# Second layer: the recurrent part placed between tiles of the pool projection, gate units placed among the decay levels, head norms taken token by token

## The edit

`pool_out` moves in the stream of weights from ahead of `zgb` to behind it. The first three `zgb` units now stand in front of levels 4, 5 and 6. The last `zgb` unit is cut in two: one tile ahead of the key transposes, one behind them. The eight tiles of `pool_out` stand among state updates and heads: two after the first four updates, two after the other four, and one at each of four places among heads and head norms. The pool branch's high and low parts (`PH_hi`, `PH_lo`) get memory of their own, behind the first layer's last norm. The heads' norms are taken with tokens on partitions: VectorE multiplies a head by gain and gate straight from PSUM, the sums of squares are columns of a 128x16 tile, root and reciprocal act on these few elements, and TensorE transposes them back, broadcast over 128 rows, for one more product.

```diff
@@ -73,7 +73,7 @@
 STREAM = [...
-          ("zq", 1), ("zv", 2), ("za", 2), ("zr", 2), ("zga", 4), ("pool_out", 2), ("zgb", 4),
+          ("zq", 1), ("zv", 2), ("za", 2), ("zr", 2), ("zga", 4), ("zgb", 4), ("pool_out", 2),
@@ -268,8 +270,8 @@
         H2_lo = place("H2_lo", [P, KT, TOK], F32R, R + KT * TOK * 4)
         GA = place("GA", [P, KT, S], F32, R + 33 * K)
         GB = place("GB", [P, KT, S], F32, R + 49 * K)
-        PH_hi = place("PH_hi", [P, 4, S], F32R, R + 49 * K)
-        PH_lo = place("PH_lo", [P, 4, S], F32R, R + 57 * K)
+        PH_hi = place("PH_hi", [P, 4, S], F32R, R + 108 * K)
+        PH_lo = place("PH_lo", [P, 4, S], F32R, R + 116 * K)
         b2 = [R + 65 * K]
 
         def second(name, shape, dtype=F32):
@@ -310,7 +312,8 @@
         ST = [place("ST0", [P, 8, P], F32, t_at), place("ST1", [P, 8, P], F32, std_at)]
         OG = place("OG", [P, 4, S], F32, k2_at)
         OG_sq = place("OG_sq", [P, 4, S], F32, sq_at)
-        OG_std = place("OG_std", [P, 4, S], F32, aa_at)
+        og_std = place("og_std", [P, 4 * TT], F32, og_at)
+        og_rstd = place("og_rstd", [P, 4 * TT], F32, og_at + 16 * TT)
         OG_hi = place("OG_hi", [P, 4, S], F32R, v2_at)
         OG_lo = place("OG_lo", [P, 4, S], F32R, s2_at)
         ffo = place("ffo", [P, 2, S], F32, R + 96 * K)
@@ -1165,10 +1168,11 @@
             for c in range(2):
                 dense_tiles(U0["zr"] + c, "zr", 2 * c, S, HT, zfree("r"))
 
+            pe.wait_ge(std_ready, NORMS.index("fin1") + 1)
             for g in range(4):
                 pe.wait_ge(pool_ready, g + 1)
                 pe.wait_ge(lmask_in, 32)
-                o = tile((ph_lo_ready, g + 1))
+                o = marks.tile = bank[4 + g]
                 mark(pe.matmul(o[:, :], pmix[:, g, :], AA[:, g, META:TOK], start=True, stop=True), ("pmix", g))
 
             def level(l):
@@ -1191,14 +1195,15 @@
             for i in range(4):
                 dense_tiles(U0["zga"] + i, "zga", 2 * i, S, HT, zfree("ga"))
                 level(i)
-            for i in range(2):
+            for i in range(3):
+                dense_tiles(U0["zgb"] + i, "zgb", 2 * i, S, HT, zfree("gb"))
+                level(4 + i)
+
+            def pooled(i, first, count):
                 dense_tiles(U0["pool_out"] + i, "pool_out", 4 * i, S, [PH_hi, PH_lo],
-                            lambda m: (ya_ready, m + 1), kt=4, ready=(ph_lo_ready, 0), count=4)
-                level(4 + i)
-            dense_tiles(U0["zgb"], "zgb", 0, S, HT, zfree("gb"))
-            level(LEVELS)
-            dense_tiles(U0["zgb"] + 1, "zgb", 2, S, HT, zfree("gb"))
-
+                            lambda m: (ya_ready, m + 1), kt=4, ready=(ph_lo_ready, 0), first=first, count=count)
+
+            dense_tiles(U0["zgb"] + 3, "zgb", 6, S, HT, zfree("gb"), count=1)
             pe.wait_ge(kd_ready, 2)
             for j in range(2):
                 o = tile((kdt_ready, j + 1))
@@ -1213,8 +1218,10 @@
                 ins = pe.transpose(o[0:META, hp * P:(hp + 1) * P], KD[:, hp, 0:META], ident[:, :])
             mark(ins, "kdm")
 
+            dense_tiles(U0["zgb"] + 3, "zgb", 6, S, HT, zfree("gb"), first=1)
             pe.wait_ge(kdt_ready, 3)
-            for c in range(-1, 7):
+
+            def update(c):
                 o = tile((st_ready, 4 * (c + 1) + 4))
                 r = slice(0, META) if c < 0 else slice((c % 2) * CHUNK, (c % 2 + 1) * CHUNK)
                 for hp in range(2):
@@ -1222,25 +1229,59 @@
                     vv = VMT[r, hp * 256:(hp + 1) * 256] if c < 0 else v2[r, c // 2, hp * 256:(hp + 1) * 256]
                     ins = pe.matmul(o[:, hp * 256:(hp + 1) * 256], kk, vv, start=True, stop=True)
                 mark(ins, ("u", c))
+            def heads(hs):
+                for h in hs:
+                    r = slice((h % 2) * LK, (h % 2 + 1) * LK)
+                    o = tile((og_n_ready, OGN[f"s{h}"]))
+                    for cp in range(TT):
+                        pe.matmul(o[:, cp * P:(cp + 1) * P], v2[:, cp, h * P:(h + 1) * P],
+                                  S2[:, h % 2, 2 * cp + h // 2, :], start=(cp == 0), stop=False)
+                    pe.wait_ge(st_ready, 32)
+                    for c in range(8):
+                        ins = pe.matmul(o[:, c * CHUNK:(c + 1) * CHUNK], ST[h // 2][r, c, :],
+                                        QE[r, h // 2, c * CHUNK:(c + 1) * CHUNK], start=False, stop=(c == 7))
+                    mark(ins, ("o", h))
+
+            def head_sums(hs):
+                if hs[0]:
+                    pe.wait_ge(og_std_ready, hs[0])
+                for h in hs:
+                    pe.wait_ge(og_sq_ready, h + 1)
+                    for tt in range(TT):
+                        ins = pe.matmul(bank[4][:, h * TT + tt:h * TT + tt + 1], OG_sq[:, h, tt * P:(tt + 1) * P],
+                                        ones[:, 0:1], start=True, stop=True)
+                    marks.tile = bank[4]
+                    mark(ins, ("og_ss", h))
+
+            def head_roots(hs):
+                for h in hs:
+                    pe.wait_ge(og_n_ready, OGN[f"r{h}"])
+                    if h == 3:
+                        pe.wait_ge(og_n_ready, OGN["n0"])
+                    o = marks.tile = bank[5 + h % 3]
+                    for tt in range(TT):
+                        ins = pe.transpose(o[:, tt * P:(tt + 1) * P],
+                                           og_rstd[:, h * TT + tt:h * TT + tt + 1].broadcast_to([P, P]), ident[:, :])
+                    mark(ins, ("og_r", h))
+
+            for c in range(-1, 3):
+                update(c)
+            pooled(0, 0, 2)
+            for c in range(3, 7):
+                update(c)
+            pooled(0, 2, 4)
             pe.wait_ge(s_ready, 4 * (LEVELS + 1))
             pe.wait_ge(qe_ready, 1)
-            for h in range(4):
-                r = slice((h % 2) * LK, (h % 2 + 1) * LK)
-                o = tile((z_copied, Z[f"o{h}"]))
-                for cp in range(TT):
-                    pe.matmul(o[:, cp * P:(cp + 1) * P], v2[:, cp, h * P:(h + 1) * P],
-                              S2[:, h % 2, 2 * cp + h // 2, :], start=(cp == 0), stop=False)
-                pe.wait_ge(st_ready, 32)
-                for c in range(8):
-                    ins = pe.matmul(o[:, c * CHUNK:(c + 1) * CHUNK], ST[h // 2][r, c, :],
-                                    QE[r, h // 2, c * CHUNK:(c + 1) * CHUNK], start=False, stop=(c == 7))
-                mark(ins, ("o", h))
-            for h in range(4):
-                pe.wait_ge(og_sq_ready, h + 1)
-                marks.tile = bank[4 + h]
-                mark(pe.matmul(bank[4 + h][:, :], ones[:, :], OG_sq[:, h, :], start=True, stop=True), ("og_ss", h))
-            for i in range(2, 4):
-                dense_tiles(U0["zgb"] + i, "zgb", 2 * i, S, HT, zfree("gb"))
+            heads((0, 1))
+            pooled(1, 0, 1)
+            head_sums((0, 1))
+            heads((2, 3))
+            pooled(1, 1, 2)
+            head_roots((0, 1))
+            head_sums((2, 3))
+            pooled(1, 2, 3)
+            head_roots((2, 3))
+            pooled(1, 3, 4)
             for i in range(2):
                 dense_tiles(U0["gla_out"] + i, "gla_out", 4 * i, S, [OG_hi, OG_lo],
                             lambda m: (y2_ready, m + 1), kt=4, ready=(og_lo_ready, 0), count=4)
@@ -1628,6 +1669,7 @@
                 for m in (2 * c, 2 * c + 1):
                     z_copy(("zr", m), f"r{m}", SR[:, m, :], func=ACT.Silu)
                 split_hi(U0["zr"] + c + 2)
+            act.wait_ge(x_ready, X_BASE["ffn"])
             for g in range(4):
                 o = done(act, ("pmix", g))
                 act.activation(PH_hi[:, g, :], o[:, :], ACT.Copy, scale=vec("pool_scale_2", g)).then_inc(ph_hi_ready, 1)
@@ -1641,37 +1683,47 @@
                 for m in (2 * i, 2 * i + 1):
                     z_copy(("zga", m), f"ga{m}", GA[:, m, :], func=ACT.Sigmoid)
                 split_hi(U0["zga"] + i + 2)
-            for i in range(2):
-                decay(4 + i)
-                done(act, ("unit", U0["pool_out"] + i))
-                split_hi(U0["pool_out"] + i + 2)
             def gates_b(i):
                 for m in (2 * i, 2 * i + 1):
                     z_copy(("zgb", m), f"gb{m}", GB[:, m, :], func=ACT.Sigmoid)
-                    if i >= 2:
-                        h = m - 4
-                        act.wait_ge(og_n_ready, h + 1)
-                        act.activation(OG_hi[:, h, :], OG[:, h, :], ACT.Copy).then_inc(og_hi_ready, 1)
                 split_hi(U0["zgb"] + i + 2)
 
-            gates_b(0)
+            for i in range(2):
+                decay(4 + i)
+                gates_b(i)
             done(act, ("lev", LEVELS - 1, 3))
             act.wait_ge(b_ready, 2)
             act.activation(QE[:, :, :], B2[:, :, META:TOK], ACT.Exp).then_inc(qe_exp, 1)
             act.activation(de[:, :, :], B2[:, :, META + CHUNK - 1:TOK:CHUNK], ACT.Exp).then_inc(qe_exp, 1)
```

(129 more changed lines are left out.)

## The program it belongs to

```python
def gla_chunk_step(S, inp):                       # chunks of 64 tokens, 4 heads, keys 64, values 128
    qc, kc, vc, ac = inp
    b = jnp.cumsum(ac, axis=2)
    decay = jnp.exp(-jnp.abs(b[:, :, :, None, :] - b[:, :, None, :, :]))
    scores = jnp.einsum('bhtk,bhsk,bhtsk->bhts', qc, kc, decay)
    o = jnp.einsum('bhts,bhsv->bhtv', scores, vc) + jnp.einsum('bhtk,bhkv->bhtv', qc * jnp.exp(b), S)
    b_end = b[:, :, -1:, :]
    S_new = jnp.exp(b_end[:, :, 0, :])[..., None] * S + jnp.einsum('bhsk,bhsv->bhkv', kc * jnp.exp(b_end - b), vc)
    return S_new, o

def hybrid_mixer(u, ...):
    a, q, k, v, r, lr, ga, gb = jnp.split(u @ w_in, IN_SPLITS, axis=-1)
    p = (multiscale_pool(a) by groups @ w_pool_mix) * pool_scale
    y_a = p @ w_pool_out                                                  # 512 -> 1024
    ...
    o = gla_chunked(q, k, v, log_a)
    o = rmsnorm_2(o, gla_norm by heads) * jax.nn.silu(r)
    y_b = o @ w_gla_out                                                   # 512 -> 1024
    m = jax.nn.sigmoid(ga) * y_a + jax.nn.sigmoid(gb) * y_b
    return m @ w_out
```

## Baseline

| | before |
|---|---|
| median of 3 runs | 1988.87 us (1986.34 to 1991.01) |
| profiled execution, time and span | 1987.41 us, 1985.6 us |
| mean granted TensorE clock | 0.976 |
| busy PE, DVE, ACT | 95%, 43%, 28% of the span |
| chain that ended last, by engine | PE 82%, DMA 9%, DVE 6%, ACT 2% |
| key transposes begin; reciprocal of the first head's norm begins | 1454.43 us; 1499.89 us |
| `w_hi` of one unit; `w_lo` of one unit | 1.90 us; 2.29 us |
| one masked copy of a level's four blocks; `QE` product; `KD` product | 3.05 us; 1.21 us; 1.25 us |

### Its profile

One profiled execution on the slowest core, in us unless ns is written; L12 is line 12 of the kernel. 1 busy time (PEld: TensorE's weight loads), 2 busy tenths in 40 slices (PEclk: granted clock), 3 DMA queues, 4 the chain that ended last, 5 costly groups with the idle time before them and its releaser, 6 DMA issues.

```text
span 1985.6 us, 20972 instructions
## 1 busy us (share of the span) xinstructions
PE 1887.4 (95%) x8906; PEld 1341.3 (68%) x8906; DVE 844.7 (43%) x1100; ACT 558.3 (28%) x737; POOL 0.2 (0%) x4
## 2 busy tenths in 40 slices
PE   5999999999999999999999888999989999999997
PEld 4788766688898774443444336987877778777785
DVE  5444255534572551111111114566746654344445
ACT  4222244433252321111100014344223332323131
POOL 0000000000000000000000000000000000000000
PEclk8999999999999999999999999999968999999999
DMA  4332211032343149999999995232211223232321
GB/s 146 103 98 86 84 48 35 22 110 85 102 153 107 64 195 370 421 421 421 421 421 421 421 422 186 64 110 67 85 43 43 85 85 95 77 103 84 105 86 43
DMA packets 148356, 324.59 MB, mean 163 GB/s; under 512 B 8736, under 2 KB 118576, under 8 KB 123696
## 3 DMA queue, kind: packets, MB, share of 16 engines
q1 hardware_dynamic: 148272, 323.37, 43.7%
HBM read 321.25 MB, written 2.10 MB: 163 GB/s over the span
## 4 chain that ended last, share of the span: by engine, by line
PE 82%; DMA 9%; DVE 6%; ACT 2%; issue 1%; SPq 0%; DVEq 0%; ACTq 0%
PE bank L544 19%; PE bank L545 18%; PE bank L546 18%; PE bank L996 10%; DMA ew_d<-in_w_exp_up 3%; DMA ew_b<-in_w_exp_up 3%; PE bank L966 2%; PE bank L727 1%; DMA raw<-in_w_exp_up 1%; PE bank L703 1%; DVE w_lo L1725 1%; PE bank L1019 1%; DMA ew_d<-in_w_exp_down 1%; ACT w_hi L1296 1%; PE bank L1187 1%
## 5 line engine op out<-in xcount | busy, mean ns | idle before, releaser
L1725 DVE TENSOR_TENSOR w_lo<-raw,w_hi 128x2048 fp32r<-128x2048 f32 x107 | 245.1, 2291 | 266.4 <-ACT w_hi L1296 240.6
L544 PE MATMUL bank<-H_hi,w_hi 128*128 128x512 f32 (+1 forms) x832 | 329.4, 396 | 18.9 <-DVE H_lo L1725 16.0
L545 PE MATMUL bank<-H_lo,w_hi 128*128 128x512 f32 (+1 forms) x832 | 323.3, 389 | 0.0
L546 PE MATMUL bank<-H_hi,w_lo 128*128 128x512 f32 (+1 forms) x832 | 323.1, 388 | 0.0
L544 PEld LDWEIGHTS bank<-H_hi,w_hi 128*128 128x128 f32 x832 | 157.3, 189 | 70.8 <-issue 26.8
L1296 ACT ACTIVATE w_hi<-raw 128x2048 fp32r<-128x2048 f32 x77 | 146.9, 1907 | 135.7 <-PE bank L546 133.8
L546 PEld LDWEIGHTS bank<-H_hi,w_lo 128*128 128x128 f32 x832 | 157.3, 189 | 35.2
L545 PEld LDWEIGHTS bank<-H_lo,w_hi 128*128 128x128 f32 x832 | 157.6, 189 | 34.4 <-issue 1.0
L544 PE MATMUL bank<-C_hi,w_hi 128*128 128x512 f32 x384 | 154.2, 402 | 6.7 <-DVE X L2375 6.7
L545 PE MATMUL bank<-C_lo,w_hi 128*128 128x512 f32 x384 | 152.4, 397 | 0.0
L546 PE MATMUL bank<-C_hi,w_lo 128*128 128x512 f32 x384 | 152.4, 397 | 0.0
(11 more groups left out here) (390 smaller groups left out, 2685.5 us busy)
## 6 DMA issues: line engine op xcount, KB each, us to landing
raw<-in_w_in SPq DMA_DIRECT2D x38, 1024.0 KB, 5.5
raw<-in_w_ff SPq DMA_DIRECT2D x32, 1024.0 KB, 5.3
ew_b<-in_w_exp_gate SPq DMA_DIRECT2D x16, 1024.0 KB, 26.7
ew_b<-in_w_exp_up SPq DMA_DIRECT2D x16, 1024.0 KB, 26.4
ew_c<-in_w_exp_up SPq DMA_DIRECT2D x16, 1024.0 KB, 25.4
ew_b<-in_w_exp_down SPq DMA_DIRECT2D x16, 1024.0 KB, 26.9
ew_c<-in_w_exp_gate SPq DMA_DIRECT2D x16, 1024.0 KB, 27.7
ew_c<-in_w_exp_down SPq DMA_DIRECT2D x16, 1024.0 KB, 27.6
```

The costliest lines, as they stand in the source:

```text
L544: pe.matmul(o, lhs[0], rhs[0], start=first, stop=False)
L545: pe.matmul(o, lhs[0], rhs[1], start=False, stop=False)
L546: return pe.matmul(o, lhs[1], rhs[0], start=False, stop=last)
L1725: return dve.tensor_tensor(out=dst, in0=src, in1=hi_part.bitcast(F32), op=ALU.subtract)
```

## A guess before measuring

TensorE bounds, losing clock and order: 26.5 us off the path, less about 1 us transposes, 3 and 2.5 us waits, leaves 19 to 20; less 3 us for heads gives 1973 us, 8 in 10 between 1964 and 1984.

## On the chip

The edit saved 1.0% of the run time.

| | before | changed |
|---|---|---|
| median | 1987.65 us (4 runs, 1986.34 to 1991.01) | 1967.77 us (4 runs, 1966.7 to 1969.13) |
| ratio, with its 95% interval | | 0.9899 [0.9885, 0.9913] |
| span of the profiled execution | 1985.6 us | 1965.1 us |
| mean granted TensorE clock | 0.976 | 0.986 |
| PE, DVE, ACT busy | 95%, 43%, 28% | 95%, 42%, 28% |

The kernel is 19.9 us faster by the medians. TensorE's busy share did not move, although the time did: a matmul at half clock is busy twice as long.

The account below looks back on a forecast made before the run.

Parts of the forecast that it names:

- about 38 us of updates, heads and norm sums: Recurrent part: these took about 38 us at half clock and become 19 us if the clock holds.
- the transposes back: Head norms: transposes for the new token-wise norms cost TensorE about 1 us.
- the new wait for the keys: Behind the last level: one 5.6 us dense tile does not quite cover the decayed keys' chain, about 3 us lost.
- the one for a bank at the third pool tile: Between the update halves: TensorE waits about 2.5 us for a PSUM bank while VectorE makes a `w_lo`.
- heads at half clock: Heads among short pool tiles: part of them may still run at half clock, taken as 3 us.
- TensorE fed without a gap among the levels: Among the levels: VectorE and ScalarE work given up by the pool branch costs nothing there, so no gain.
- The other side: New key wait or first heads: clock stays down, returning about 23 us, 1992 us; slower by over 0.2% given 0.04.
- Covering the waits: Between updates, heads and norm sums: 7.5 us of waiting is covered by a dense tile or pool tiles.

Follow-up runs that it names:

- the second set: The changed kernel as it is, timed again beside the kernel before and the kernel with head norms over channels: 1963.88 us (4 runs), ratio 0.987.

## Looking back

### Why the prediction was right, and what it missed

The forecast was 1973 us, in a range of 1964 to 1984, and the kernel took 1967.77 us, 19.9 us less than before.

The main cause of the measured outcome is TensorE's clock. Before, the recurrent part ran at half clock (1.2 of 2.4 GHz) for about 41 us: a mean clock of 0.66 from 1440 to 1500 us. In the changed kernel it is 0.97 there, and the same updates and heads took 10.8 + 22.5 us before and 5.1 + 11.9 us after: 16.3 us. With the same work but all pool tiles put back behind the updates and heads, the mean clock there was 0.66 again, the stretch from pool mixing to `gla_out` grew from 187.0 to 206.5 us (208.6 before the change), and the kernel took 1983.2 us. TensorE's waits in that run were only 1.4 us longer than in the changed kernel.

- The forecast halved about 38 us of updates, heads and norm sums. The size before was right, 10.8 + 22.5 + 4.75 = 38.1 us, and updates and heads became 17.0 us, as forecast. The norms did not shrink: 4.75 us became 5.1. Not all of the 4.75 us had been at half clock, as the clock came back some 3.3 us into them; at full clock two of these four products of 512 columns take 1.7 us (in the kernel with norms over channels), so all four 3.4 us, where the forecast had 2. The new form of the sums is no cheaper (3.4 us), and the transposes back came to 1.7 us where 1 us was forecast. This term was 2.1 us too good.
- The forecast took 3 us for the new wait for the keys and 2.5 us for the one for a bank at the third pool tile: measured 1.5 and 2.4 us. The first was too large: VectorE's chain of low part (2.29 us), masked copies (3.04 us) and two products (1.21 and 1.25 us) took 7.5 us and began 0.2 us before the last level had ended, so that the dense tile of 5.6 us left little uncovered.
- The forecast allowed 3 us for heads at half clock: the heads kept the full clock. Eight matmuls of the third pool tile lost it instead, behind its wait, for 1.5 us, and in a second execution of the same kernel not even those.
- The forecast had TensorE fed without a gap among the levels, so that the pool branch gives nothing back there: this is the step that failed. It is true between the levels (one unit and level took 14.1 us before and after), but the kernel before already had a wait of 2.13 us just ahead of them, of the first gate tile for a bank in which the pool branch's product still lay, followed by matmuls of 0.63 us instead of 0.40. The change put these products into banks of their own, which the prediction passed over. It gained 3.9 us there; with this part alone the kernel took 1984.1 us against 1987.5 (ratio 0.9986, interval 0.9974 to 0.9997).
- The other side, that the clock falls at the new wait or in the heads and the short pool tiles don't bring it back, did not happen; the run with the pool tiles behind the heads shows what it would have cost, a kernel of 1983.2 us.

That the sum came so near is in part luck. It forecast a gain of about 16 us. The missed step gave 3.9 us more, the two waits 1.6 us and the heads 1.5 us; the norms gave 2.1 us less, and outside the stretch 1.1 us were lost.

Covering the waits was right as a mechanism, but small as saved waiting (3.5 us). Its worth lies in the clock. With the old order kept and 48 useless matmuls put into its waits, the updates ran at full clock and the kernel took 1982.5 us, 5 us less than before, in spite of 11 us more work. The head norms by tokens are not shown to be a source of the gain: with the norms over channels the kernel took 1967.3 us, and the changed kernel timed beside it 1963.9 us, with intervals that overlap, though VectorE's two reciprocals then took 6.56 us instead of 0.33 and TensorE waited 3.2 us for the last heads.

The Trainium skill (TensorE: Matmul & The Clock Gate, section "What's actually happening") puts it that "the default state is throttled, and activity releases the throttle". The fall during TensorE's waits agrees. The other half agrees only in part: in the kernel before, TensorE was busy without a gap from 1480 to 1495 us with heads, at 0.50 throughout; the measurement decides, and by it these small matmuls did not release the throttle.

### What to carry to other kernels

When PE is busy but the granted clock reads 0.50, price the stretch at half its length, but only up to the instruction at which the clock comes back (here in the middle of the norm sums), and look for what stood idle just ahead of it; a few dense tiles moved into those waits can be worth far more than the waits themselves. Place the dense tiles where the small matmuls wait for another engine (here among the updates), and let a long row of small matmuls begin right behind dense work, with no wait in it. List every wait of the engine that bounds the kernel, also those outside the stretch that a change is about: a tile that takes one of the ring's four banks and is read late stops whatever comes four tiles on (here for 2.13 us).

### What the runs showed of the hardware

- Small matmuls (64x64 and 128x128, float32) in a row left the clock where it was: 15 us of them without a gap stayed at 0.50 in the kernel before, and 11.9 us of them stayed at 1.00 where four heads stood in one row behind pool tiles.
- Short waits among such matmuls came right ahead of a fall: three of 0.5 us each between updates, in the kernel with all pool tiles behind the heads, or one of 1.36 us in a head, in the kernel before with filler in its waits. Between dense tiles, the single wait of 1.52 us for the keys cost no clock (1.00 from 1435 to 1455 us in the changed kernel).
- The same wait of 2.44 us, in the same kernel, was followed by 3.4 us at half clock in one execution and by none in another. The Trainium skill (TensorE: Matmul & The Clock Gate, section "What's actually happening") says of the window in which the chip watches TensorE's activity that it "doesn't reset when your kernel starts". That would let the place of a wait decide whether the clock falls; these two executions fit it and do not show it.
- The changed kernel's time wandered from 1961.2 to 1969.1 us over both sets of runs. In the second set the slowest execution (1968.3 us) had a mean granted clock of 0.983 and the fastest (1961.2 us) 0.991; where in the kernel the clock was lost is not shown.
- A sum over 128 partitions cost the same whether 512 columns were streamed against ones (1.7 us for two heads) or the data were the weights and one column was streamed (eight matmuls, sixteen records, 1.7 us).
